# Loading the sorted token rows after the second expert's weights

## The edit

The six loads of sorted rows, with the wait for the scatter ahead of them, move behind the loads of expert 1's gate, up and down weights in SyncE's program. Nothing else is changed.

```diff
@@ -359,15 +359,15 @@
             sp.wait_ge(S("fin_done"), 1)
             load_gate_up(0, 0)
             load_down(0, 0)
-            for t in range(6):
-                if t == 0:
-                    sp.wait_ge(S("tok_sent"), 16 * 6)
-                sp.dma_start(hsr[:, t, :], hsd[t * P:(t + 1) * P, :]).then_inc(S(f"hs_in{t}"), 16)
             sp.wait_ge(S("unit_used"), 15)
             load_gate_up(1, 1)
             sp.wait_ge(S("yt_done"), 4)
             sp.wait_ge(S("modd_in5"), 16)
             load_down(1, 1)
+            for t in range(6):
+                if t == 0:
+                    sp.wait_ge(S("tok_sent"), 16 * 6)
+                sp.dma_start(hsr[:, t, :], hsd[t * P:(t + 1) * P, :]).then_inc(S(f"hs_in{t}"), 16)
             sp.wait_ge(S("hs_ready"), 12)
             sp.wait_ge(S("pad_sent"), 32)
             load_gate_up(2, 2)
```

## The computation

```python
def _moe(h, router_w, router_b, w_gate, w_up, w_down):
    scores = jax.nn.sigmoid((h @ router_w).astype(jnp.float32))
    ...
    w = w / jnp.sum(w, axis=-1, keepdims=True)
    gates = jnp.sum(jax.nn.one_hot(expert, N_EXPERTS, dtype=jnp.float32) * w[..., None], axis=1)
    hg = jnp.einsum('td,edf->tef', h, w_gate)
    hu = jnp.einsum('td,edf->tef', h, w_up)
    act = jax.nn.silu(hg) * hu * gates[..., None].astype(h.dtype)
    return jnp.einsum('tef,efd->td', act, w_down)

def _layer(x, mod, s0, lp, router_w, router_b):
    ...
    h2 = _rmsnorm(x, lp['norm2_w']) * (1.0 + scale2) + shift2
    moe_out = _moe(h2.reshape(-1, D_MODEL), router_w, router_b, lp['w_gate'], lp['w_up'], lp['w_down'])
    x = x + gate2 * moe_out.reshape(x.shape)
```

## Baseline

| what | value |
|---|---|
| median of 3 runs | 607.57 us (607.22 to 611.42) |
| the profiled execution's own time | 607.22 us |
| its span in the profile | 605.3 us |
| TensorE busy | 485.7 us (80%) |
| mean DMA rate | 272 GB/s over the span |

### Profiler output for the unedited kernel

How to read it: one execution, slowest core, us unless ns; L and a number is a source line. 1 busy time by engine, 2 the same in 40 slices (tenths; PEclk the granted TensorE clock), 3 DMA queues, 4 the chain that set the end, 5 groups by cost and what they waited for, 6 DMA issues and landing times.

```text
span 605.3 us, 7520 instructions
## 1 busy us (share of the span) xinstructions
PE 485.7 (80%) x2624; PEld 230.6 (38%) x2625; DVE 223.9 (37%) x616; ACT 142.7 (24%) x263; POOL 85.9 (14%) x177
## 2 busy tenths in 40 slices
PE   2879889999989999960979899999978686879800
PEld 1225589544469544530422233333322222223200
DVE  3689855999993204560211101101100000000027
ACT  3555842710148200310211000101100000000123
POOL 2000602888000132004000000000000000000030
PEclk9988989999999999985879999999999999998965
DMA  8990240831995950107999966699999999996162
GB/s 302 369 343 0 104 158 3 296 139 61 389 387 216 379 208 1 69 2 296 415 424 405 391 224 242 246 384 427 424 423 423 424 423 424 424 423 249 26 225 104
DMA packets 38032, 164.52 MB, mean 272 GB/s; under 512 B 2776, under 2 KB 3544, under 8 KB 32240
## 3 DMA queue, kind: packets, MB, share of 16 engines
q1 hardware_dynamic: 31120, 145.79, 61.0%
q10 hardware_dynamic: 4608, 10.86, 5.0%
q0 software_dynamic: 2272, 7.46, 3.5%
HBM read 152.76 MB, written 11.34 MB: 271 GB/s over the span
## 4 chain that ended last, share of the span: by engine, by line
issue 51%; PE 30%; DVE 8%; DMA 5%; ACT 4%; POOL 1%; ACTq 0%; POOLq 0%; DVEq 0%
PE psum L604 7%; PE psum L487 3%; PE psum L553 3%; PE psum L479 3%; PE psum L509 3%; DMA arena<-in_x_sample 2%; PE psum L578 2%; PE psum L418 2%; DMA arena<-in_w_mod 2%; PE psum L598 2%; ACT arena L802 1%; POOL sorted_tokens L1519 1%; PE psum L628 1%; DMA arena<-sorted_outputs,pos_u 1%; PE psum L575 1%
## 5 line engine op out<-in xcount | busy, mean ns | idle before, releaser
L676 PE MATMUL psum<-arena 128*64 128x512 f32 x672 | 159.7, 630 | 37.2 <-DMA arena<-in_w_up 26.4
L676 PEld LDWEIGHTS psum<-arena 128*64 128x64 f32 x672 | 51.1, 145 | 132.2 <-issue 108.8
L689 PE MATMUL psum<-arena 128*64 128x512 f32 x336 | 75.8, 592 | 2.3 <-ACTq L972 2.3
L1364 DVE TENSOR_TENSOR arena<-arena,psum 128x256 f32<-128x256 f32 x21 | 8.9, 422 | 183.6 <-ACT arena L956 183.6
L1527 POOL DMA_INDIRECT arena<-sorted_outputs,pos_u x6 | 5.7, 950 | 298.7 <-DMA sorted_outputs<-arena 297.2
L689 PEld LDWEIGHTS psum<-arena 128*64 128x64 f32 x336 | 25.3, 137 | 48.6 <-issue 48.6
L956 ACT ACTIVATE arena<-psum 128x256 f32<-128x256 f32 x21 | 8.0, 383 | 145.7 <-PE psum L676 130.3
L604 PE MATMUL psum<-arena 128*128 128x512 f32 x96 | 41.5, 592 | 0.0
L418 PE MATMUL psum<-arena 128*2 128x256 f32 x256 | 30.7, 395 | 0.7 <-DMA arena<-in_w_mod 0.7
L961 ACT ACTIVATE arena<-psum 128x512 f32<-128x512 f32 x21 | 12.5, 597 | 66.7 <-PE psum L689 66.7
L604 PEld LDWEIGHTS psum<-arena 128*128 128x128 f32 x96 | 18.2, 190 | 22.3 <-issue 22.0
(11 more groups left out here) (278 smaller groups left out, 586.2 us busy)
## 6 DMA issues: line engine op xcount, KB each, us to landing
arena<-in_w_gate SPq DMA_DIRECT2D x16, 2048.0 KB, 16.4
arena<-in_w_up SPq DMA_DIRECT2D x16, 2048.0 KB, 21.4
arena<-in_w_down SPq DMA_DIRECT2D x16, 2048.0 KB, 21.5
arena<-in_w_mod SPq DMA_DIRECT2D x12, 2048.0 KB, 13.3
arena<-in_w_in SPq DMA_DIRECT2D x3, 2048.0 KB, 19.1
sorted_outputs<-arena ACTq DMA_DIRECT2D x42, 128.0 KB, 6.3
arena<-in_w_out SPq DMA_DIRECT2D x2, 2048.0 KB, 17.6
arena<-modulation_rows ACTq DMA_DIRECT2D x3, 1024.0 KB, 10.2
```

What stands on the lines that cost most here:

```text
L676: last = mm(bank[0][HALF * t:HALF * t + HALF, :], xs[:, k, :], gu[:, :, k, t * 256:t * 256 + 256], start=(k == 0), stop=(k == KD - 1))
L689: last = mm(bank[4][HALF * h:HALF * h + HALF, :], hiddenT[:, s * P + t * HALF:s * P + t * HALF + HALF], dn[:, 2 * t + s, h * 512:h * 512 + ...
```

## On the chip

Slower: a run takes 1.5% more time than it did.

| what | before | after |
|---|---|---|
| median of the runs of this comparison | 609.2 us (607.22 to 611.42, 4 runs) | 617.9 us (616.31 to 621.74, 4 runs) |
| the profiled execution's own time | 607.22 us | 621.26 us |
| its span | 605.3 us | 619.4 us |

The changed kernel is slower: its time is 1.0147 times that of the kernel before, with an interval of 1.0105 to 1.019. That is about 9 us, and the median lies above the range of 607.5 to 616.5 us. Over more executions the distance is a little larger: all 17 of the changed kernel on record have a median of 617.77 us, and 23 of the kernel before, run beside the experiments, one of 607.39 us, 10.4 us less.

A forecast was written before the change was run, and what follows sets the result against it. The path from the router to the first expert's sorted rows was taken to bound the kernel; 607.6 us plus 4.4 us of later TensorE start gave 612.0 us, between 607.5 and 616.5.

The forecast's parts named there:

- The weights start about 16 us earlier: SyncE's issue of expert 1's weights: the change lets their 6.3 MB start about 16 us earlier, buffers being free from about 266.8.
- The lead of the weights is worth nothing: Expert 1's gate matmuls at 307.14 wait for VectorE's staging, not a weight; from 346 to 368 DMA is only 52% busy.
- Little afterwards gives the delay back: After the first transposes: little regains TensorE's late start of about 4.4 us, so 607.6 us becomes 612.0 us.
- The scatter shares the engines with the weights: DMA engines from 266.8: 6.3 MB weights plus 3.0 MB scatter at 414 GB/s take 22.4 us, to 289.2.
- The rival that the scatter keeps its own pace: Weights finish before the scatter ends, rows still land near 286, time stays 607.6 us; no chance of its own given.
- The sorted rows queue behind the weights: Ahead of the first expert: sorted rows stand behind the weights; their first tile (0.5 MB, 1.3 us) lands near 290.5.
- TensorE starts 4.4 us later: TensorE's first transposes of sorted rows: they start about 4.4 us later than 286.12, after the first tile lands near 290.5.

## Looking back

### Why the prediction was right in its direction and too small in its size

The change issues the second expert's weights (6.3 MB) ahead of the sorted token rows, so that they run beside the scatter that sorts the rows. The main cause of the measured slowdown (617.9 us against 609.2 us, 1.0147 times, 1.0105 to 1.019) is contention for the DMA engines: the scatter, on which the first expert waits, took 4.0 us from issue to landing before and 13.5 us after (medians of its six parts), and the first transposes of the sorted rows came 24.3 us after the scatter's first issue instead of 14.2 us. Four kernels bear this out (their ratios are to 607.39 us, the median of 23 runs of the kernel before beside them). With all early bytes (6.3 MB) but the rows on another engine's queue the time stayed at 617.58 us (1.0164); with 4.2 MB early it was 613.24 us (1.0102); with 2.1 MB early 607.05 us (0.9999); with the order of the change but only 1.05 MB early 609.21 us (1.0012).

The delay follows the bytes. In the kernel before, the scatter's first packet moves 1.6 us after its first issue. At that point about 2.1 MB of the weights had moved in the changed kernel and in those with 4.2 and 2.1 MB early (2.08, 2.08 and 2.03 MB). What was still to move, 4.21, 2.11 and 0.07 MB, takes 10.2, 5.1 and 0.2 us at 414 GB/s, the rate of the saturated stretch before (an estimate). Counted from the scatter's first issue, the rows were asked for 10.1, 5.3 and 0.0 us later than before.

Point by point:

- "The weights start about 16 us earlier": roughly. Counted from the end of the modulation matmuls, the gate weights were issued 18.8 us earlier than before and the down weights 13.0 us, since SyncE first waited 6.0 us for the modulation rows. Gate and up weights kept the DMA engines 98% busy meanwhile (274 to 278).
- "The lead of the weights is worth nothing": right. TensorE waits for VectorE, not for weights, at the second expert (1.57 us before, 1.55 us after), and later the DMA engines have slack (52% busy from 346 to 368 before, 50% from 368 to 390 after). Leaving out 5.2 MB of the second expert's weights left the time at 1.0012 of that before (0.9972 to 1.0052). In the changed kernel the lead became an idle stretch of the DMA engines, 7 and 0 GB/s from 307 to 316.
- "Little afterwards gives the delay back": right. From the first transposes to the last expert's matmuls there are 284.5 us before and 284.4 us after.
- "The scatter shares the engines with the weights": right, and it is the cause. The rival that the scatter keeps its own pace fell: from 276 to 282 it had 4.5% of the engines' time.
- "The sorted rows queue behind the weights": this missed. SyncE asks for the rows only when the scatter has landed, at 297.19, and by then the weights were in (the last were issued at 278.03 and took 17.0 us, to 295.0). On a queue of their own the rows came no earlier (617.58 us). The sum did not hang on this step, since it put the rows behind the whole drain, weights and scatter, either way.
- "TensorE starts 4.4 us later": this is the step that failed, a term of less than half the measured size. It measured 10.1 us. The sum let weights and scatter drain at 414 GB/s from the first weight's issue on, 22.4 us, and added 1.3 us for the first tile of rows. Measured, it was 26.0 us from the first weight's issue (271.20) to the rows' load (297.19), 9.45 MB at 363 GB/s: 3.6 us more. An estimate from the traces shares these out. The weights began slowly: 2.08 MB moved in the first 6.6 us (0.05 MB of it in the first microsecond), which is 5.0 us of work at 414 GB/s, so 1.6 us were lost. And the scatter by itself was priced too low: in the kernel before it took 9.3 us from its first packet to the rows' load (273.5 to 282.77), not the 7.2 us that 3.0 MB take at 414 GB/s, 2.0 us more. Last, the first tile needed 3.4 us from its load to the transposes (297.19 to 300.55), not 1.3 us; the kernel before shows the same 3.35 us (282.77 to 286.12), and it was at hand. 3.6 and 2.1 us are the missing 5.7 us.

The Trainium skill, in DMA: Bandwidth & Descriptors, under Rules for kernel authors, says that spreading transfers over several issuing engines does not help bandwidth, since they all run on the same 16 DMA engines and interleave there. The trace agrees: the scatter, issued by GpSimd, and the weights, issued by SyncE, shared the 16 engines, 38.6% and 60.4% of them from 282 to 290. The kernel with the rows on ScalarE's queue is no test of it, since the weights had landed there (288.1) before the rows were asked for (290.27).

### What to carry to other kernels

A queue that stands idle at a wait is not a free slot if the transfer that the wait is for uses the same DMA engines: 6.3 MB started beside a 3.15 MB scatter on the path put the landing of its last part, and with it the load of the rows, 10.1 us later. Before a load is pulled forward, see whether anything waits for it (here nothing did), and how many bytes fit before the critical transfer moves: 2.1 MB fitted at no cost, 4.2 MB cost 1.0%. And price a dependent transfer from the issue to the first instruction that uses it, as a row shows it, and not by its bytes over the peak rate.

### What the runs showed of the hardware that was not expected

The scatter did not get an even share of the DMA engines. From 276 to 282, beside gate and up weights, whose packets are about 15 KB (2.38 MB in 161 packets), it moved 27 packets of about 4 KB; in the kernel before, 1.63 MB of it moved from 272 to 278, the same six microseconds counted from its first issue. The traces show two reasons. The first is a late start: in the 4.0 us after the first issue (276.24 to 280.24) none of its packets moved, beside 120 of the weights, while in the kernel before the first moved after 1.6 us. The second is the size of the packets: in the next four microseconds both queues moved 74 packets, but these were 1.09 MB of weights and 0.30 MB of rows. From 282 to 290 the weights' packets are about 5 KB on the mean (1.70 MB in 336) and the two queues moved nearly the same number of packets, 336 and 341.

The Trainium skill, in DMA: Bandwidth & Descriptors, under Queues, rings and completion order, says that each DMA engine goes round its queues and changes over only at the end of a packet. The even counts agree with that, 74 to 74 with packets of very different size and 336 to 341 later.

The late start stands also in the kernel with the rows on ScalarE's queue and in that with 4.2 MB early: no packet of the scatter moved in the 4.0 us after its first issue. In the kernel with only the gate weights early, which were through sooner, the first moved after 1.6 us. What holds the first packets back beside gate and up weights is open. For the time it probably mattered little, though no run takes it apart: the DMA engines were full while the scatter waited (98% and 100% from 274 to 283), the rows wait until the last of the scatter has landed, and the kernel with 4.2 MB early came out near what its bytes alone give (a ratio of 1.0102 against 1.008 expected).
